# Eighteen of 22 up-projection slots per layer as seven block products (2x2 Strassen form)

## What was changed

Four slots of a layer stay as they were (NS). For the other 18, a slot's 1,024 x 256 weight block is cut in 2x2 (512 rows x 128 columns each) and the normalised activations h in 2x2 (512 features x 256 tokens each). Seven products of 512 x 128 by 512 x 256, each in the same three float32r parts, replace eight: sums of weight blocks (s1 to s4) are made by VectorE per slot, sums of h blocks (h_t) once per layer; some partial results are copied by ScalarE from one bank region to another (seed) and products accumulate on them, others are added by VectorE (block_sums). GpSimd multiplies h by rms (normalise) and makes every low part of the block slots. The convolution of these slots reads the banks directly. The gated values of a layer are kept in float32 and split at its end, and x_res is written to memory and read back (x_spill2) to make room. The diff, cut; the old loops that it removes are in the listing above:

```diff
+NS = 4
+S_S = S_F + NS
+SZ = S_D - S_S
+PLAIN = SLOTS - SZ
+HALVES = 2 * PLAIN
 UNITS = 4 * HEADS
...
+    H_VECTOR, H_POOL = (0, 1, 2, 3), (4, 5, 6)
...
+    def region(z, r):
+        at = 3 * (z % 2)
+        b, c = {"c11": (at, 0), "c12": (at + 1, 0), "c21": (at + 2, 0), "c22": (at + 2, 1), "m5": (6, 0)}[r]
+        return banks[:, b, SEQ * c:SEQ * (c + 1)]
...
+            def normalise(j):
+                for k in (0, 2):
+                    pool.wait_ge(h_gain_ok, l * KT + 4 * j + k + 2)
+                    pool.wait_ge(rms_ok, 2 * l + 2)
+                    nc.gpsimd.tensor_tensor(h[j][:, k:k + 2, :], h[j][:, k:k + 2, :],
+                                            rms[:, :].unsqueeze(1).to_broadcast([P, 2, N]), ALU.mult).then_inc(h_ok[j], 1)
+            def operand_lo(q):
+                pool.wait_ge(h_hi_ok, l * 7 + H_ACT.index(q) + 1)
...
+                nc.gpsimd.tensor_tensor(h_lo(q), h_source(q), f32(h_hi(q)), ALU.subtract).then_inc(h_lo_pool, 1)
+            def block_lo(z, n):
+                Z, p = l * SZ + z, z % 2
+                t = s_temp(z)
+                out, src, hi = ((a1_lo[p][:, :, :], raw[p][:, :, 0:P], a1_hi[p][:, :, :]),
+                                (s12_lo[p][:, :, :], s12[t][:, :, :], s12_hi[p][:, :, :]),
+                                (s34_lo[p][:, :, :], s34[t][:, :, :], s34_hi[p][:, :, :]),
+                                (a22_lo[p], raw[p][:, 4:8, P:2 * P], a22_hi[p]))[n]
+                pool.wait_ge(s_hi, 4 * Z + n + 1)
+                nc.gpsimd.tensor_tensor(out, src, f32(hi), ALU.subtract).then_inc(s_lo, 1)
+            normalise(0)
+            split(S_F + 2)
+            normalise(1)
+            split(S_F + 3)
+            block_lo(0, 0)
+            block_lo(0, 1)
+            operand_lo(4)
+            block_lo(0, 2)
+            operand_lo(5)
+            block_lo(0, 3)
+            operand_lo(6)
+            for z in range(1, SZ):
+                for n in range(4):
+                    block_lo(z, n)
...
+            def block_hi(z, n):
+                Z, p = l * SZ + z, z % 2
+                t = s_temp(z)
+                out, src = ((a1_hi[p][:, :, :], raw[p][:, :, 0:P]), (s12_hi[p][:, :, :], s12[t][:, :, :]),
+                            (s34_hi[p][:, :, :], s34[t][:, :, :]), (a22_hi[p], raw[p][:, 4:8, P:2 * P]))[n]
+                if n == 0:
+                    sc.wait_ge(raw_in[p], l * SLOTS * 8 + 16 * ((S_S + z) // 2 + 1))
+                    if z < 2:
+                        sc.wait_ge(proj_done, proj_n(l, S_S + z - 2, 1))
+                    else:
+                        sc.wait_ge(block_done, 7 * (Z - 2) + 7)
+                if n == 1:
+                    sc.wait_ge(s_add, 4 * Z + 3)
+                if n == 2:
+                    sc.wait_ge(s_add, 4 * Z + 4)
...
+                nc.scalar.activation(out, src, ACT.Copy).then_inc(s_hi, 1)
+            def seed(z, n):
+                Z = l * SZ + z
...
+                sc.wait_ge(block_done, 7 * Z + n + 1)
+                out = (region(z, "c12"), m5[z % 2][:, :], region(z, "c21"))[n]
+                nc.scalar.activation(out, region(z, ("c11", "m5", "c12")[n]), ACT.Copy).then_inc(seeded, 1)
+            def block_centre(z, half):
+                Z, ab, i = l * SZ + z, z % 2, (NS + z) // 2
+                if half == 0:
+                    sc.wait_ge(block_sum, 2 * Z + 2)
+                else:
+                    sc.wait_ge(block_done, 7 * Z + 7)
+                if ab == 0:
+                    sc.wait_ge(gated_ok, (l * FSLOT + i - 1) * 2 + half + 1)
+                if ab:
+                    sc.wait_ge(act_ok, (l * FSLOT + i) * 2 + half + 1)
+                nc.scalar.activation(conv[half][:, :, :], half_out(z, half), ACT.Identity,
+                                     bias=tap(3, ab, 2 * i + half), scale=tap(1, ab, 2 * i + half)).then_inc(conv1_ok, 1)
+            def gated_hi(t):
+                sc.wait_ge(gated_ok, (l * FSLOT + t) * 2 + 2)
+                sc.wait_ge(block_done, 7 * (l * SZ + SZ - 1) + (1, 2, 2, 3, 3, 4, 5, 5, 6, 7, 7)[t])
+                nc.scalar.activation(g_hi[:, 2 * t:2 * t + 2, :], g_f32[:, 2 * t:2 * t + 2, :], ACT.Copy).then_inc(g_hi_ok, 2)
...
+            split(S_F + 1)
+            round_sum(2 * l + 1)
+            for m in range(KT):
+                gain_h(m)
+            nc.scalar.preload_act_table_set(LN_EXP)
+            norm_rms(2 * l + 1)
+            conv_centre(0, 0, 0)
+            split(S_F + 2)
+            gelu(0, 0)
+            conv_centre(0, 0, 1)
+            operand_hi(0)
+            gelu(0, 1)
+            conv_centre(1, 0, 0)
+            operand_hi(3)
+            split(S_F + 3)
+            conv_centre(1, 0, 1)
+            for q in H_ACT[2:5]:
+                operand_hi(q)
+            conv_centre(0, 1, 0)
+            gelu(1, 0)
+            for q in H_ACT[5:]:
+                operand_hi(q)
+            block_hi(0, 0)
+            conv_centre(0, 1, 1)
+            gelu(1, 1)
+            for n in range(1, 4):
+                block_hi(0, n)
+            conv_centre(1, 1, 0)
+            conv_centre(1, 1, 1)
+            for z in range(SZ):
+                i = (NS + z - 1) // 2
+                if z:
+                    for half in range(2):
+                        block_centre(z - 1, half)
+                seed(z, 0)
+                if z < SZ - 1:
+                    block_hi(z + 1, 0)
+                    seed(z, 1)
+                    block_hi(z + 1, 1)
+                else:
+                    seed(z, 1)
+                    split(S_D, n=DCH[0][1] if l < DEPTH - 1 else 2 * OCH[0][1])
+                    gated_hi(0)
+                seed(z, 2)
+                if z < SZ - 1:
+                    block_hi(z + 1, 2)
+                    block_hi(z + 1, 3)
+                else:
+                    for t in (1, 2):
+                        gated_hi(t)
+                if z % 2:
+                    for half in range(2):
+                        gelu(i, half)
+            for t in range(3, 5):
+                gated_hi(t)
+            for half in range(2):
+                block_centre(SZ - 1, half)
+            for t in range(5, 8):
+                gated_hi(t)
+            split(S_D + 1, n=DCH[1][1] if l < DEPTH - 1 else 2 * OCH[1][1])
+            for t in range(8, FSLOT):
+                gated_hi(t)
...
+            def convolve(ab, i, half, u):
+                c, k, t = conv[half], conv_count(ab, i, half), 2 * i + half
+                ve.wait_ge(conv1_ok, k)
+                nc.vector.scalar_tensor_tensor(c[:, :, 1:SEQ], u[:, :, 0:SEQ - 1], tap(0, ab, t),
+                                               c[:, :, 1:SEQ], ALU.mult, ALU.add).then_inc(conv0_ok, 1)
+                ve.wait_ge(conv0_ok, k)
+                nc.vector.scalar_tensor_tensor(c[:, :, 0:SEQ - 1], u[:, :, 1:SEQ], tap(2, ab, t),
+                                               c[:, :, 0:SEQ - 1], ALU.mult, ALU.add).then_inc(conv2_ok, 1)
+                if ab:
+                    ve.wait_ge(conv2_ok, k)
+                    ve.wait_ge(act_ok, (l * FSLOT + i) * 2 + (half + 1))
+                    nc.vector.tensor_tensor(g_f32[:, t, :], act[half][:, :, :].rearrange("p r n -> p (r n)"),
+                                            c[:, :, :].rearrange("p r n -> p (r n)"), ALU.mult).then_inc(gated_ok, 1)
...
+            def h_sum(n):
+                out = h_t[:, n, :, :]
+                if n == 0:
+                    ve.wait_ge(h_ok[0], 2 * l + 2)
+                    nc.vector.tensor_tensor(out, h_block(0, 1), h_block(0, 0), ALU.subtract).then_inc(h_t_ok, 1)
+                if n == 1:
+                    ve.wait_ge(h_ok[1], 2 * l + 2)
+                    ve.wait_ge(h_t_ok, 4 * l + 1)
+                    nc.vector.tensor_tensor(out, h_block(1, 1), h_t[:, 0, :, :], ALU.subtract).then_inc(h_t_ok, 1)
...
+            def operand_lo(q):
+                ve.wait_ge(h_hi_ok, l * 7 + H_ACT.index(q) + 1)
...
+                nc.vector.tensor_tensor(h_lo(q), h_source(q), f32(h_hi(q)), ALU.subtract).then_inc(h_lo_vector, 1)
...
+            def block_adds(z):
+                Z, r, t = l * SZ + z, raw[z % 2], s_temp(z)
+                a11, a12, a21, a22_ = r[:, 0:4, 0:P], r[:, 4:8, 0:P], r[:, 0:4, P:2 * P], r[:, 4:8, P:2 * P]
+                s1, s2, s3, s4 = s12[t][:, 0:4, :], s12[t][:, 4:8, :], s34[t][:, 0:4, :], s34[t][:, 4:8, :]
+                ve.wait_ge(raw_in[z % 2], l * SLOTS * 8 + 16 * ((S_S + z) // 2 + 1))
+                if z == 0:
+                    ve.wait_ge(h_lo_vector, l * 4 + 4)
+                    ve.wait_ge(h_t_ok, l * 4 + 4)
+                elif z < 3:
+                    ve.wait_ge(proj_done, proj_n(l, S_S - 1, 1))
                 else:
...
+                    ve.wait_ge(s_hi, 4 * (Z - 2) + 3)
+                    ve.wait_ge(s_lo, 4 * (Z - 2) + 3)
+                nc.vector.tensor_tensor(s1, a21, a22_, ALU.add).then_inc(s_add, 1)
+                nc.vector.tensor_tensor(s3, a11, a21, ALU.subtract).then_inc(s_add, 1)
```

(222 more changed lines are left out.)

188 lines of the change are left out of this document (95 added, 93 removed).

## The computation

```python
def conv_gated_mlp(h, w_up, conv_w, conv_b, w_down):
    s = h.shape[1]
    up = h @ w_up                      # (512 tokens, 1024) @ (1024, 2 * 2816)
    pad = jnp.pad(up, ((0, 0), (half, half), (0, 0)))
    conv = sum(pad[:, j:j + s] * conv_w[j] for j in range(CONV_W)) + conv_b
    a, b = jnp.split(conv, 2, axis=-1)
    return (jax.nn.gelu(a) * b) @ w_down
...
        x = x + conv_gated_mlp(rmsnorm(x, g_ffn[l]), w_up[l], conv_w[l], conv_b[l], w_down[l])
```

## The kernel as it stood

| | us |
|---|---|
| median of 3 executions (1703.55 to 1704.3) | 1703.73 |
| span of the profiled execution | 1701.6 |
| TensorE matmul busy | 1693.1 (99%) |
| VectorE busy | 972.4 (57%) |
| ScalarE busy | 745.5 (44%) |
| GpSimd busy | 665.8 (39%) |

### Its profile

How to read it: one execution, slowest core, us unless ns; L and a number is a source line. 1 busy time by engine, 2 the same in 40 slices (tenths; PEclk the granted TensorE clock), 3 DMA queues, 4 the chain that set the end, 5 groups by cost and what they waited for, 6 DMA issues and landing times.

```text
span 1701.6 us, 22224 instructions
## 1 busy us (share of the span) xinstructions
PE 1693.1 (99%) x7865; PEld 1413.9 (83%) x7865; DVE 972.4 (57%) x1564; ACT 745.5 (44%) x1347; POOL 665.8 (39%) x806
## 2 busy tenths in 40 slices
PE   9999999999999999999999999999999999999998
PEld 7888888888888888888888888888888888888886
DVE  4778866433337766731146788755433476677612
ACT  4766654222345444432256667432323444444222
POOL 3444333333354444434344334324333544444232
PEclk9999999999999999999999999999999999999999
DMA  7322222223223222232252222322242232222322
GB/s 259 125 75 77 92 80 99 99 81 142 98 100 99 99 99 92 90 101 93 98 192 92 83 75 75 118 81 87 86 148 99 77 122 99 95 91 88 109 93 81
DMA packets 146710, 173.93 MB, mean 102 GB/s; under 512 B 2976, under 2 KB 130642, under 8 KB 146130
## 3 DMA queue, kind: packets, MB, share of 16 engines
q1 hardware_dynamic: 146514, 172.96, 30.4%
q10 hardware_dynamic: 128, 0.09, 0.0%
HBM read 166.73 MB, written 6.31 MB: 102 GB/s over the span
## 4 chain that ended last, share of the span: by engine, by line
PE 99%; DVE 0%; ACT 0%; DMA 0%; issue 0%; SPq 0%; ACTq 0%
PE bank L1495 25%; PE bank L1497 25%; PE bank L1496 25%; PE bank L1530 3%; PE bank L1531 3%; PE bank L1532 3%; PE bank L1763 2%; PE bank L1762 2%; PE bank L1761 2%; PE bank L1559 2%; PE bank L1586 2%; PE bank L1661 1%; PE bank L1570 1%; PE bank L1426 1%; PE bank L1476 1%; PE bank L1689 0%
## 5 line engine op out<-in xcount | busy, mean ns | idle before, releaser
L504 POOL TENSOR_TENSOR w_lo<-raw,w_hi 128x256 fp32r<-128x256 f32 x776 | 630.2, 846 | 998.9 <-ACT w_hi L569 998.9
L1495 PE MATMUL bank<-xg_hi,w_hi 128*128 128x512 f32 x1344 | 524.7, 390 | 0.0
L1496 PE MATMUL bank<-xg_lo,w_hi 128*128 128x512 f32 x1344 | 523.4, 389 | 0.0
L1497 PE MATMUL bank<-xg_hi,w_lo 128*128 128x512 f32 x1344 | 523.0, 389 | 0.0
L1497 PEld LDWEIGHTS bank<-xg_hi,w_lo 128*128 128x128 f32 x1344 | 252.3, 188 | 53.1
L1495 PEld LDWEIGHTS bank<-xg_hi,w_hi 128*128 128x128 f32 x1344 | 252.5, 188 | 51.3 <-POOL w_lo L504 0.5
L1496 PEld LDWEIGHTS bank<-xg_lo,w_hi 128*128 128x128 f32 x1344 | 252.5, 188 | 51.1 <-issue 0.2
L1009 DVE TENSOR_TENSOR w_lo<-raw,w_hi 128x768 fp32r<-128x768 f32 (+2 forms) x146 | 125.0, 856 | 188.9 <-ACT w_hi L568 188.7
L569 ACT ACTIVATE w_hi<-raw 128x1280 fp32r<-128x1280 f32 (+2 forms) x147 | 194.0, 1320 | 0.0
L568 ACT ACTIVATE w_hi<-raw 128x768 fp32r<-128x768 f32 (+2 forms) x147 | 110.5, 751 | 181.0 <-PE bank L1497 90.4
L835 ACT ACTIVATE conv<-up,conv_par 128x512 f32<-128x512 f32 x88 | 71.8, 816 | 129.1 <-DVE up L1273 129.1
(11 more groups left out here) (191 smaller groups left out, 2593.0 us busy)
## 6 DMA issues: line engine op xcount, KB each, us to landing
raw<-in_w_in SPq DMA_DIRECT2D x55, 1024.0 KB, 5.0
raw<-in_w_up SPq DMA_DIRECT2D x44, 1024.0 KB, 5.0
raw<-in_w_br SPq DMA_DIRECT2D x16, 1024.0 KB, 4.8
raw<-in_w_down SPq DMA_DIRECT2D x12, 1024.0 KB, 4.8
raw<-in_w_out SPq DMA_DIRECT2D x8, 1024.0 KB, 4.8
raw<-in_w_down SPq DMA_DIRECT2D x8, 896.0 KB, 4.5
x_spill<-x_res SPq DMA_DIRECT2D x2, 2048.0 KB, 7.5
x_res<-x_spill SPq DMA_DIRECT2D x2, 2048.0 KB, 9.2
```

Of the source, the lines that this page charges most:

```text
L504: last = nc.gpsimd.tensor_tensor(w_lo[p_][:, k, :], raw[p_][:, k, :], f32(w_hi[p_][:, k, :]), ALU.subtract)
L1495: nc.tensor.matmul(out, w_hi[w][:, k, cols], x_hi[:, a, :], start=first and k == 0, stop=False)
L1496: nc.tensor.matmul(out, w_hi[w][:, k, cols], x_lo[:, a, :], start=False, stop=False)
L1497: mm = nc.tensor.matmul(out, w_lo[w][:, k, cols], x_hi[:, a, :], start=False, stop=last and k == kt - 1)
```

## Expected

TensorE, never idle before, was taken as the bound, helped only by cheaper matmuls and continued feeding. The terms -29 + 12 + 36 + 4 = +23 us gave 1727 us, range 1692 to 1768.

## On the chip

The edit cost 4.2% of the run time.

The kernel with block products took 1776.74 us (median, 1771.03 to 1778.72) against 1703.8 us: ratio 1.0421, 95% interval 1.0409 to 1.0434, 72.9 us slower. The profiled execution of after took 1771.03 us, span 1769.2, so its trace accounts for 67.6 us.

The account below looks back on a forecast made before the run.

Parts of the forecast that it names:

- the four terms of the sum: Over the whole kernel: -29 us cheaper matmuls, +12 slots losing time, +36 late up-projection starts, +4 entering the down-projection; together +23.
- the path behind the larger one: At each layer's up-projection start: in-order work from normalise through ScalarE and VectorE to GpSimd's operands, 18 us late per layer.
- TensorE's own saving: In 36 block slots: 84 matmuls of 0.120 us replace 48 of 0.227, 10.1 us against 10.9 a slot, 29 us saved.
- The steady block slots: Feeding TensorE, with GpSimd near 10 us a slot and VectorE about as full: 0.35 us lost per slot, +12 us.
- The start: Beginning of each layer's up-projection: GpSimd and VectorE preparation makes TensorE wait, 18 us per layer, +36 us.
- The chain: Up-projection start: normalise, ScalarE's fourth split, VectorE's operands, GpSimd's operands run in order; about 4 plus 14 us late.
- The chain's first half: Up-projection start: from GpSimd's normalise to ScalarE's fourth split, about 4 us late.
- Its second half: Up-projection start: on through VectorE's operands to GpSimd's, about 14 us late in the first block.
- the forecast 14: First block slot of each layer: about 14 us late, through VectorE's operands to GpSimd's.
- The leave into the down-projection: Passage from the up-projection's block slots into the down-projection: +4 us.
- The other side named in the prediction: Start overlaps, GpSimd stays at 2.4 us per thousand elements, TensorE waits little: 1685 us; faster by over 0.2% had chance 0.23.

## Afterwards

### Why the prediction was wrong

The kernel was forecast slower by 23 us, at 1727 (1692 to 1768); it came out slower by 72.9, at 1776.7. The direction was right. Two of the four terms of the sum were far too small, and of the path behind the larger one only the first half was right.

The main cause of the measured outcome: VectorE's operations with two inputs in SBUF are held up while GpSimd's subtractions read SBUF, and the change gives both engines more of just these. An addition of weight blocks takes 0.68 us alone and 1.6 us on average in the block slots. With GpSimd writing zeros instead of low parts through the whole block stage the kernel took 1713.1 us, 63.7 us less. Writing zeros is shorter work for GpSimd too (0.95 us against 2.5 to 2.7), but in the steady slots no engine that TensorE follows was waiting for it, and in the first block slot TensorE waited 0.4 us for its low parts. That it is the reading is shown by VectorE's gate product (two inputs in SBUF): begun while GpSimd writes zeros it took 0.69 us, all 32 times, against 1.34 on average beside the subtractions. The Trainium skill, page "SBUF — State Buffer", section "Who interferes with whom", says that a VectorE instruction with two SBUF inputs contends with a GpSimd instruction that reads SBUF. This trace agrees: beside GpSimd the convolution rises from 0.75 to 2.88 us where it reads SBUF twice, and stays at 0.74 us where one input comes from a bank.

- TensorE's own saving, 84 matmuls of 0.120 us for 48 of 0.227, 29 us in all: right. Freed of the hold-up, each slot took 10.08 us against 10.88.
- The steady block slots were to lose 0.35 us each, 12 us in all, on the ground that GpSimd needs 8.4 to 10 us a slot and VectorE is about as full. This term was mis-sized: a slot lost 0.85 us, and with zeros written in the later slots the kernel gained 31.0 us. The prediction charged the hold-up to GpSimd, whose 9.6 us a slot it had about right, and none to VectorE. VectorE is the engine that filled the slot: about 7.3 us of work alone (4 x 0.69 + 4 x 0.75 + 0.69 + 2 x 0.43) became 10.9.
- The start was to cost 18 us per layer, 4 in the fourth plain slot and 14 in the first block slot. This is the step that failed by most: it cost 7 and 25 us, some 66 us for both layers against 36. The chain was added up with VectorE's operations at 0.69 us, taken from one with an input in a bank, the form that GpSimd does not hold up. With zeros in place of the start's low parts the first block slot fell from 35.4 to 20.1 and 20.7 us and the kernel by 30.5 us: 15 us of hold-up per layer.
- The chain's first half is the one that the trace shows: GpSimd's normalisation delays ScalarE's split and with it VectorE's, for which TensorE waits 4.7 us. With a constant written instead of the normalisation that wait and the 7 us of lateness were gone; hold-up and shorter work are not told apart there. Its second half, through VectorE's operands to GpSimd's, is not: TensorE waited 13.2 us for ScalarE's copies, which stood behind VectorE, and 5.9 for VectorE's first bank sum.
- What is left of the first block slot, 10 to 12 us too much, stayed in every run without GpSimd's reads there, with the normalisation left out too (21 to 22 us). That this is near the forecast 14 is luck, as the forecast path ended in GpSimd's operands, which these runs do not compute. In the run without the normalisation 7.3 us of it were waits for ScalarE.
- The rest of the start: TensorE waited long enough for its granted clock to fall to half (1.2 GHz) for 27 us per layer, which the prediction had not thought of. Keeping TensorE busy through the first block slot kept the clock up; the kernel took 1772.8 us, which is within the spread of the changed kernel (1771.0 to 1778.7), and the slot still took 34.6 us.
- The leave into the down-projection was put at 4 us. The trace's 67.6 us leave about 2 us for it: 67.6 + 28.8 saved by TensorE - 66.5 for both starts (the second block slot of each among them) - 28 for the 32 later slots. It is a remainder and was not measured by itself.
- The other side named in the prediction, that the start overlaps and GpSimd stays at 2.4 us per thousand elements, did not happen: its low parts went to 2.5 to 2.7 us, and the start overlapped least of all.

The trace of the kernel before had the hold-up already, with GpSimd's short pieces (first GpSimd, then VectorE's convolution, which takes 0.75 us alone):

```profile
540.98 5.48 POOL L504 TENSOR_TENSOR w_lo<-raw,w_hi 128x256 fp32r<-128x256 f32 x5 [7.04 <-ACT w_hi L569]
```
```profile
544.64 1.22 DVE L1279 SCALAR_TENSOR_TENSOR conv<-up,conv_par,conv 128x510 f32<-128x510 f32 x1
```

### What to carry to other kernels

Before work is put on VectorE and GpSimd side by side, add up the time of VectorE's operations with two SBUF inputs and of GpSimd's reading ones, as if they ran one behind the other; here 3.4 + 8.4 = 11.8 us, an estimate from durations alone, stood against 10.1 us that TensorE needs, and the slot took 10.9. Cutting GpSimd's instructions shorter shortens the single waits but gives GpSimd more work: the same low parts in pieces of 256 elements brought additions down to 1.1 us, and the kernel took 26 us more, with GpSimd busy 92% of the block stage. A trade of TensorE time for elementwise work wants its price in VectorE's durations beside GpSimd, and its set-up counted once per layer.

### What the runs showed of the hardware

A 256-column matmul with its weight load keeps a spacing of 0.120 us over whole slots, not half of the 0.227 us at 512 columns. The Trainium skill, page "TensorE: Matmul & The Clock Gate", section "Back-to-back issue gap", lists 262 and 518 cycles for these sizes as isolated gaps, 0.109 and 0.216 us at 2.4 GHz; the spacing measured here is some 0.011 us longer at both, and the measurement decides.

VectorE's loss is a full block: a convolution of 0.75 us that began 0.5 us into the first of two GpSimd instructions of 2.8 us took 2.88 us and ended 0.6 us after that instruction. First GpSimd's, then VectorE's line of the changed kernel:

```profile
568.66 5.59 POOL L666 TENSOR_TENSOR s_lo<-s,s_hi 128x1024 fp32r<-128x1024 f32 x2
```
```profile
569.17 2.88 DVE L1522 SCALAR_TENSOR_TENSOR conv<-up,par,conv 128x510 f32<-128x510 f32 x1
```

ScalarE's rounding of 1,024 elements took 1.05 us beside GpSimd's subtractions and beside its zeros.
